# Norms between sub-layers: scale multiplied ahead of the statistics, shift added in the split, first gate slot cut by K

### What does this kernel compute?

```python
def rmsnorm(x, g):
    xf = x.astype(jnp.float32)
    y = xf * lax.rsqrt(jnp.mean(xf * xf, axis=-1, keepdims=True) + EPS)
    return (y * g.astype(jnp.float32)).astype(x.dtype)

# in each layer l (DEPTH = 2)
    h = rmsnorm(x, P['g_norm1'][l]) * (1 + scale1) + shift1
    ... = jnp.split(h @ P['w_in'][l], IN_SPLITS, axis=-1)     # four mixers, gates
    x = x + gate1 * (jnp.sum(gates * proj, axis=2) @ P['w_o'][l])
    h2 = rmsnorm(x, P['g_norm2'][l]) * (1 + scale2) + shift2
    f = swiglu(h2, w_g, w_u, w_d)          # layer 0: dense, D_FF = 3584
    f = moe_swiglu(h2, w_router, ...)      # layer 1: top 2 of 8 experts
    x = x + gate2 * f
```

### What was edited?

For norms 1, 2 and 3:

- the scale is multiplied into `xT` ahead of the reciprocal root (`norm_premix`), partly ahead of the last residual; after the reciprocal one multiplication for each pair of tiles is left (`norm_mix`);
- for norms 1 and 2 the shift is no longer added on its own: ScalarE adds it as the bias of the high part, VectorE adds it within the low part (`norm_shift_lo`), in pieces of 128x128; for norm 3 it is one addition for each pair;
- the residual and the square of the last two tiles are done one tile at a time; the last output half writes its last tile to another bank, and the last half of the down projection goes tile by tile;
- the first two weight pieces of the next slot are split ahead of the last residual;
- the first gate slot is cut by K like the `tok` slot: each of its four pieces takes two channel tiles of the input for all four output tiles;
- the second `ada` slot is loaded after the slot of the norm instead of ahead of it, and some `keep_busy` matmuls are gone.

```diff
@@ -223,15 +223,19 @@
     for l in range(DEPTH):
         h = 0
         for kind, i, n in MIXER:
-            for k in range(h, h + n):
-                slots += [("ada", a, c, 0) for a, c in ada_before("mix", l, k)]
-            slots.append((kind, l, i, n))
+            units = [("ada", a, c, 0) for k in range(h, h + n) for a, c in ada_before("mix", l, k)]
+            if l and h == 0:
+                slots += [units[0], (kind, l, i, n), units[1]]
+            else:
+                slots += units + [(kind, l, i, n)]
             h += n
         if l == 0:
             for j, (kind, c) in enumerate(FFN):
-                for k in (2 * j, 2 * j + 1):
-                    slots += [("ada", a, b, 0) for a, b in ada_before("ff", 0, k)]
-                slots.append((kind, 0, c, 2))
+                units = [("ada", a, b, 0) for k in (2 * j, 2 * j + 1) for a, b in ada_before("ff", 0, k)]
+                if j == 0:
+                    slots += [units[0], (kind, 0, c, 2), units[1]]
+                else:
+                    slots += units + [(kind, 0, c, 2)]
     return slots
...
@@ -497,7 +504,7 @@
                 k, w, part = 1, 1024, whole[:, n:n + 1, :]
             elif kind == "na_v":
                 k, w, part = 4, width, whole[:, 4 * n:4 * n + 4, :]
-            elif kind in ("tok", "na_qk"):
+            elif kind in ("tok", "na_qk") or kind == "gate" and i == 0:
                 k, w, part = 2, width, whole[:, 2 * n:2 * n + 2, :]
             else:
                 k, w, part = 8, P, whole[:, :, P * n:P * n + P]
@@ -740,6 +747,10 @@
 
                 act.activation(sq[:, 2 * p:2 * p + 2, :], xT[:, 2 * p:2 * p + 2, :], ACT.Square).then_inc(sq_done, 1)
 
+            def square_tile(j):
+
+                act.activation(sq[:, j, :], xT[:, j, :], ACT.Square).then_inc(sq_done, 1)
...
             def norm_hi(n):
 
+                if n:
+                    l, s = divmod(n, 2)
+                    for k in range(KT):
+                        if k % 2 == 0:
+                            act.wait_ge(hF_done, 4 * n + k // 2 + 1)
+                        for g in range(2):
+                            act.activation(hT_hi[:, k, TOK * g:TOK * g + TOK], hF[:, k, TOK * g:TOK * g + TOK],
+                                           ACT.Identity, bias=modT[:, l, 24 * s + k, g:g + 1]).then_inc(h_hi, 1)
+                    return
                     keep_vectors(3 if h == 14 else 2)
                 if h > M_O:
 
-                    for p in ((h - M_O - 1,) if h < M_HALVES - 1 else (2, 3)):
-                        act.wait_ge(wo_read, 4 * l + p + 1)
-                        square(p)
+                    act.wait_ge(wo_read, 5 * l + h - M_O)
+                    square(h - M_O - 1)
+                if h == M_HALVES - 1:
+                    for j in (6, 7):
+                        act.wait_ge(wo_read, 5 * l + j - 2)
+                        square_tile(j)
...
@@ -942,12 +969,14 @@
                     for a in units_before(H - 1):
                         keep_ada(a)
                 if n:
+                    hi(H, 0)
+                    hi(H, 1)
                     task(H - 1)
-                    hi(H, 0)
                     norm_root(n)
-                    hi(H, 1)
+                    hi(H + 1, 0)
+                    hi(H + 1, 1)
                 else:
-                    for c_ in range(2):
+                    for c_ in range(2) if not (H and norm_before(H - 1)) else ():
                         hi(H, c_)
@@ -1190,6 +1219,34 @@
                 link(stt(scaleT[:, s, k:k + count, :], modT[:, l, 24 * s + 8 + k:24 * s + 8 + k + count, :], 1.0,
                          vecT[:, l, at:at + count].unsqueeze(2).to_broadcast([P, count, 2]), ALU.add, ALU.mult))
 
+            def norm_premix(n, k):
+
+                s = n % 2
+                x, h = (t[:, k:k + 2, :].rearrange("p k (g t) -> p k g t", g=2) for t in (xT, hF))
+                return tt(h, x, scaleT[:, s, k:k + 2, :].unsqueeze(3).to_broadcast([P, 2, 2, TOK]), ALU.mult)
+
+            def norm_mix(k):
+
+                return tt(hF[:, k:k + 2, :], hF[:, k:k + 2, :], rstd.unsqueeze(1).to_broadcast([P, 2, NT]), ALU.mult)
+
+            def norm_shift(n, k):
+
+                l, s = divmod(n, 2)
+                h = hF[:, k:k + 2, :].rearrange("p k (g t) -> p k g t", g=2)
+                shift = modT[:, l, 24 * s + k:24 * s + k + 2, :]
+                return tt(h, h, shift.unsqueeze(3).to_broadcast([P, 2, 2, TOK]), ALU.add)
+
+            def norm_shift_lo(n, k):
+
+                l, s = divmod(n, 2)
+                for kk in (k, k + 1):
+                    for g in range(2):
+                        dve.wait_ge(h_hi, 4 + 16 * (n - 1) + 2 * kk + g + 1)
+                        ins = stt(hT_lo[:, kk, TOK * g:TOK * g + TOK], hF[:, kk, TOK * g:TOK * g + TOK],
+                                  modT[:, l, 24 * s + kk, g:g + 1],
+                                  hT_hi[:, kk, TOK * g:TOK * g + TOK].bitcast(F32), ALU.add, ALU.subtract)
+                ins.then_inc(h_lo, 1)
+
@@ -1215,23 +1272,46 @@
                 dve.wait_ge(sd_done, n + 1)
                 link(dve.reciprocal(rstd, rstd))
 
-            def norm_apply(n, H=None):
+            def norm_first_half(n, H):
 
                 norm_scale(n, 0, KT)
+                if n < 3:
+                    lo(H, 0)
+                    lo(H, 1)
+                if n % 2:
+                    dve.wait_ge(wo_read, 5 * (n // 2) + 3)
+                    for k in (0, 2, 4):
+                        norm_premix(n, k)
+
+            def norm_chain(n, H):
+
+                if n % 2:
+                    dve.wait_ge(wo_read, 5 * (n // 2) + 5)
+                    link(norm_premix(n, 6))
+                    norm_mean(n)
+                else:
+                    dve.wait_ge(ff_read, 5)
+                    for k in (0, 2, 4):
+                        norm_premix(n, k)
+                    norm_mean(n)
+                    link(norm_premix(n, 6))
                 norm_root_inverse(n)
-                link(norm_unit(0))
-                norm_modulate(n, 0)
+                if n == 3:
+                    link(norm_mix(0))
+                    for k in range(0, KT, 2):
+                        ins = norm_mix(k + 2) if k + 2 < KT else None
+                        norm_shift(n, k).then_inc(hF_done, 1)
+                        if ins is not None:
+                            link(ins)
+                    return
+                norm_mix(0).then_inc(hF_done, 1)
                 for k in range(0, KT, 2):
                     if k + 2 < KT:
-                        ins = norm_unit(k + 2)
-                        if n < 3:
-                            norm_lo(n, k)
-                            if k == 0:
-                                lo(H, 1)
-                        link(ins)
-                        norm_modulate(n, k + 2)
-                    elif n < 3:
-                        norm_lo(n, k)
+                        norm_mix(k + 2).then_inc(hF_done, 1)
+                    if k == KT - 2:
+                        lo(H + 1, 0)
+                    norm_shift_lo(n, k)
+                lo(H + 1, 1)
@@ -1519,14 +1599,17 @@
                             ALU.subtract).then_inc(merged_lo, 1)
                 if M_O <= h:
 
-                    dve.wait_ge(piece_used, 2 * (MIX[l][h] + 1))
                     for jj in range(2):
                         j = 2 * (h - M_O) + jj
+                        if h == M_HALVES - 1 or jj == 0:
+                            dve.wait_ge(piece_used, 2 * MIX[l][h] + (jj + 1 if h == M_HALVES - 1 else 2))
                         for g in range(2):
                             r = xT[:, j, TOK * g:TOK * g + TOK]
                             a = 256 * jj + TOK * g
-                            ins = stt(r, ps[:, h - M_O, a:a + TOK], modT[:, l, 16 + j, g:g + 1], r, ALU.mult, ALU.add)
-                    ins.then_inc(wo_read, 1)
+                            ins = stt(r, ps[:, 4 if j == KT - 1 else h - M_O, a:a + TOK], modT[:, l, 16 + j, g:g + 1],
+                                      r, ALU.mult, ALU.add)
+                        if h == M_HALVES - 1 or jj:
+                            ins.then_inc(wo_read, 1)
@@ -1556,7 +1639,7 @@
                             a = 256 * (j % 2) + TOK * g
                             ins = stt(r, ps[:, 4 + j // 2, a:a + TOK], modT[:, 0, 40 + j, g:g + 1], r,
                                       ALU.mult, ALU.add)
-                        if j % 2:
+                        if j % 2 or j == KT - 2:
                             ins.then_inc(ff_read, 1)
@@ -1572,20 +1655,19 @@
             for H in range(HALVES):
                 n = norm_before(H)
                 if H and not n:
-                    if H not in (MIX[0][8], MIX[1][8]):
+                    if H not in (MIX[0][8], MIX[1][8]) and not norm_before(H - 1):
                         for c_ in range(2):
                             lo(H, c_)
                     task(H - 1)
```

(84 more changed lines are left out.)

### Where does the old version spend its time?

One profiled execution on the slowest core, in us unless ns is written; L12 is line 12 of the kernel. 1 busy time (PEld: TensorE's weight loads), 2 busy tenths in 40 slices (PEclk: granted clock), 3 DMA queues, 4 the chain that ended last, 5 costly groups with the idle time before them and its releaser, 6 DMA issues.

```text
span 1725.0 us, 29424 instructions
## 1 busy us (share of the span) xinstructions
PE 1652.5 (96%) x12987; PEld 1058.9 (61%) x12987; DVE 705.6 (41%) x1079; ACT 554.1 (32%) x849; POOL 90.4 (5%) x105
## 2 busy tenths in 40 slices
PE   6999999999999999999999979999999998899998
PEld 4799988998999799998756323333333332333323
DVE  3578676544444667766886120101101002011111
ACT  3554534434333455553745111111011111111111
POOL 3110032000000010023000000000000000000000
PEclk9999999999999999999999989999999999999999
DMA  9564588677765454445788999999998999999996
GB/s 355 169 222 154 197 292 250 240 270 248 277 251 216 166 182 162 159 154 191 272 322 338 388 408 413 414 412 413 409 401 351 373 393 413 410 415 413 403 414 253
DMA packets 159456, 525.44 MB, mean 305 GB/s; under 512 B 5204, under 2 KB 11570, under 8 KB 152160
## 3 DMA queue, kind: packets, MB, share of 16 engines
q1 hardware_dynamic: 157088, 519.68, 78.5%
q0 software_dynamic: 2240, 3.88, 0.9%
HBM read 521.80 MB, written 1.74 MB: 303 GB/s over the span
## 4 chain that ended last, share of the span: by engine, by line
PE 77%; DVE 8%; DMA 7%; SPq 3%; ACT 2%; issue 2%; POOL 1%; ACTq 0%; DVEq 0%; POOLq 0%
PE ps L1828 12%; PE ps L1830 11%; PE ps L1829 11%; PE ps L2419 11%; PE ps L2329 9%; PE ps L2324 6%; DMA e_raw<-in_w_e_gate_dram 4%; SPq L603 3%; PE ps L2340 3%; PE ps L2316 2%; PE ps L1834 2%; DVE wlo L1161 2%; PE ps L1898 2%; PE ps L2256 2%; DMA raw<-in_w_in_dram 1%
## 5 line engine op out<-in xcount | busy, mean ns | idle before, releaser
L1828 PE MATMUL ps<-acts_hi,whi 128*128 128x256 f32 x1600 | 460.9, 288 | 11.7 <-DVE wlo L1161 4.6
L1829 PE MATMUL ps<-acts_lo,whi 128*128 128x256 f32 x1600 | 452.9, 283 | 0.0
L1830 PE MATMUL ps<-acts_hi,wlo 128*128 128x256 f32 x1600 | 452.8, 283 | 0.0
L1161 DVE TENSOR_TENSOR wlo<-raw,whi 128x1024 fp32r<-128x1024 f32 (+1 forms) x220 | 264.6, 1243 | 165.9 <-ACT whi L727 165.8
L1828 PEld LDWEIGHTS ps<-acts_hi,whi 128*128 128x128 f32 x1600 | 306.6, 192 | 31.0 <-issue 21.0
L1829 PEld LDWEIGHTS ps<-acts_lo,whi 128*128 128x128 f32 x1600 | 306.8, 192 | 0.8 <-issue 0.7
L1830 PEld LDWEIGHTS ps<-acts_hi,wlo 128*128 128x128 f32 x1600 | 306.7, 192 | 0.0
L727 ACT ACTIVATE whi<-raw 128x1024 fp32r<-128x1024 f32 (+1 forms) x220 | 219.6, 1049 | 58.3 <-DMA raw<-in_w_ff_gate_dram 23.9
L2324 PE MATMUL ps<-e_raw,KTt 128*32 128x512 f32 x384 | 167.5, 592 | 1.7 <-DMA e_raw<-in_w_e_gate_dram 1.3
L2329 PE MATMUL ps<-e_raw,KTt 128*32 128x512 f32 x1104 | 161.3, 593 | 0.0
L2419 PE MATMUL ps<-e_raw,QT 128*32 128x512 f32 x1040 | 146.7, 600 | 0.0
(11 more groups left out here) (351 smaller groups left out, 2232.8 us busy)
## 6 DMA issues: line engine op xcount, KB each, us to landing
e_raw<-in_w_e_down_dram SPq DMA_DIRECT2D x38, 2048.0 KB, 18.7
e_raw<-in_w_e_gate_dram SPq DMA_DIRECT2D x36, 2048.0 KB, 16.5
e_raw<-in_w_e_up_dram SPq DMA_DIRECT2D x34, 2048.0 KB, 19.3
raw<-in_w_ada_dram SPq DMA_DIRECT2D x24, 2048.0 KB, 7.9
raw<-in_w_in_dram SPq DMA_DIRECT2D x22, 2048.0 KB, 8.2
raw<-in_w_e_up_dram SPq DMA_DIRECT2D x22, 2048.0 KB, 14.4
raw<-in_w_e_gate_dram SPq DMA_DIRECT2D x20, 2048.0 KB, 17.6
raw<-in_w_e_down_dram SPq DMA_DIRECT2D x18, 2048.0 KB, 16.7
```

The lines of the kernel that those rows point to most:

```text
L1161: tt(w, part, h.bitcast(F32), ALU.subtract).then_inc(lo_piece, 1)
L1828: mm(out, a_hi, b_hi, start=start, stop=False, skip_group_check=shared)
L1829: mm(out, a_hi, b_lo, start=False, stop=False, skip_group_check=shared)
L1830: return mm(out, a_lo, b_hi, start=False, stop=stop, skip_group_check=shared)
```

### How fast was the old version?

| what | value |
|---|---|
| time, median of 3 runs (lowest to highest) | 1726.29 us (1726.11 to 1727.05) |
| the profiled execution's own time | 1726.84 us |
| its span in the profile | 1725.0 us |
| PE busy, share of the span | 1652.5 us, 96% |
| DVE busy | 705.6 us, 41% |
| ACT busy | 554.1 us, 32% |
| HBM traffic over the span | 303 GB/s |
| PE in the chain that ended last | 77% |
| DVE in that chain | 8% |
| DMA in that chain | 7% |
| granted clock of PE | 0.9 or more in all but one of 40 slices |

### Faster or slower?

Faster: a run takes 0.65% less time than it did.

The changed kernel takes 1715.37 us (median of 4 runs, 1713.43 to 1716.27) against 1726.2 us of the kernel before on the same chip (4 runs, 1725.0 to 1727.05). The ratio is 0.9935 with a 95% interval of 0.9923 to 0.9947, which is 11.2 us less (9.1 to 13.3). The forecast was 1710.5 us: the direction holds, the time lies 1.1 us inside the upper end of the stated range (1704.5 to 1716.5), and nearly a third of the forecast gain is missing.

The account below looks back on a forecast made before the run. TensorE's needed matmuls bound the dense part, with waits for VectorE's chain at norms 1 to 3. Gains 8.7 + 5.7 + 2 = 16.4 us, less a little for later loads, gave 1710.5 us, range 1704.5 to 1716.5.

Parts of the forecast that it names:

- the gain at 5.7 us: Norm 2: 6 us gained, less up to 0.5 us of new waits; entered in the sum as 5.7 us.
- The first half was to start 8.3 us behind the start of the sums: Norm 2, tok slot: first pair expected at 574.6 us, where the slot started at 577.09 before.
- The second half was to start 6.7 us after the first: Norm 2, tok slot: second half expected near 581.3 us, after the conditioning transposes, instead of 587.27.
- the shifts alone: Norm 2: without separate shifts, first pair at 574.6 us and second half near 581.3; gain 6 us.
- 6.9 us instead of 8.7: Norm 1: gain 8.7 us forecast, from an earlier first pair and later pairs every 1.8 us.
- one tile's residual, square and sum are left behind the last matmul: Norm 1: only this work follows the last output matmul, with weight splits out of the way.
- the reciprocal at 285.7 us and the first pair at 290.1: Norm 1: reciprocal instead of 287.51; then 1.75 us reciprocal, 0.69 multiplication, about 2 for eight split operations.
- nothing instead of 1.5 to 3 us: Norm 3: gain 1.5 to 3 us from an earlier reciprocal and shorter pairs; 2 us in the sum.
- router matmuls bound it: Norm 3: after the earlier reciprocal and shorter pairs, router matmuls bound it; gain still 1.5 to 3 us.
- a reciprocal 1.6 us earlier: Norm 3: reciprocal 1.6 us earlier than 817.41, part of the 1.5 to 3 us gain.
- What was saved does pass on: Dense part: time saved passes on whole, as expert loads are released by its end and by norm 3.
- The strongest way to the other side: Behind each norm: early splits delay residuals, idle TensorE gets 1.2 GHz some 8 us; near 1731 us; slower 0.02.

### Why was the prediction right in direction and too high in size?

**The main cause of the measured gain.** Ahead of norms 1 and 2 TensorE has nothing useful to do until the normed activations and the next slot's weights are split. The change shortens that wait from three sides, and the sides overlap. Lengths are compared by stage: a stage runs from the first sum matmul of a norm (`ps<-big,ones`, right behind the sub-layer's last useful matmul) to that of the next norm, and the last one from norm 3's sums to the first routing matmul. The stages gain 6.9 us at norm 1, 5.9 at norm 2 and nothing at norm 3, 12.7 us together.

The largest single part that was measured is the arithmetic. The scale is multiplied in ahead of the reciprocal root and the shift folded into the high and low parts, and a pair of channel tiles then costs VectorE 1.66 us (293.35 to 295.01) instead of 2.42. Two pairs of norm 1 in the kernel before:

```profile
294.60 0.69 DVE L1195 TENSOR_TENSOR big<-xT,big 128x512 f32<-128x512 f32 x1
...
297.02 0.68 DVE L1195 TENSOR_TENSOR big<-xT,big 128x512 f32<-128x512 f32 x1
```

Added alone to a kernel that has the one-tile residuals, the arithmetic took the median from 1725.03 to 1718.25 us, and 6.5 of the 12.7 us by stages. With it in place the early weight splits add 0.7 us at norm 1 and 2.1 at norm 2, the cut of the gate slot by K 2.2 us at norm 1. Taken out one at a time from the full change, the three cost only 3.7, 3.0 and 2.5 us: with one of them gone, the others still cover part of the same wait. For the same reason the arithmetic is not the cause by itself: splits and cut together, with the old arithmetic, gain 8.2 us over the kernel with the one-tile residuals. At norm 2, where the cut plays no part, the arithmetic alone brings 3.0 us and the splits alone 2.7. How splits and cut share at norm 1 without the arithmetic was not run, and the scale ahead of the reciprocal and the folded shift were not taken apart. The one-tile residuals and squares with the new order of the last down half and of the conditioning slot, all else as before, left the time as it was (ratio 1.0, 0.999 to 1.0009) and gained 0.9 us by stages.

**Norm 2: the size right, in part by luck.** The prediction put the gain at 5.7 us, from no separate shifts and the second half of the slot starting soon after the first; 5.9 us was measured. Two steps were off and cancel. The first half was to start 8.3 us behind the start of the sums and started 9.6 us behind (561.83 to 571.45): its first pair was ready at 570.7, and the fillers ran on. The second half was to start 6.7 us after the first and starts 5.5 us after it, with 10.2 before. So it comes 15.1 us behind the start of the sums, where 15.0 was forecast. The prediction named the shifts alone as the cause here. The early weight splits are worth about as much: with them undone, the second half waits 1.19 us for its weights and norm 2 loses 2.1 us.

**Norm 1: the mechanism right, the size too high, 6.9 us instead of 8.7.** The step that failed is "one tile's residual, square and sum are left behind the last matmul", with the reciprocal at 285.7 us and the first pair at 290.1, which is 3.5 and 7.9 us behind the last output matmul. The residual of one tile is indeed shorter (0.61 us instead of 1.12, with the one-tile residuals and little else), but that moved nothing. The sum did not shrink: TensorE runs all its sum matmuls after the last output matmul, 16 instructions in 3.61 us, because they come after it in its program. It was so before the change too, where VectorE had waited 2.33 us for them. So the mean still comes 3.7 us behind the last matmul, and the reciprocal 4.6 us behind it instead of 5.3; the 0.7 us are those of a weight split that no longer stands between the two. The Trainium skill, "PSUM — Partial Sum Buffer", section "Engine vs sequencer instructions", says that matmuls start and complete in program order; the trace agrees: the last residual was done at 285.5 us, and VectorE then, after one multiplication, stood idle 2.11 us for sums that end at 288.2. The first pair was ready at 293.4 us, 8.8 us behind the last output matmul.

On top of this come the six fillers (`keep_busy`, 12 instructions), to which the prediction gave no term: they ended at 294.25 us. With three of them norm 1 took 0.8 us less and norm 2 0.6 us less. Both misses are one list of TensorE's own work: sums 3.5, conditioning products 3.6 and fillers 2.5 us put the slot's earliest start 9.6 us behind the last output matmul (284.63 to 294.25), and there it started. The forecast was 7.9 us; the 1.7 us between are nearly all of the 1.8 us that norm 1 fell short.

**Norm 3: wrong, nothing instead of 1.5 to 3 us.** The prediction itself said that router matmuls bound it, and still counted a gain from a reciprocal 1.6 us earlier. That step failed: the reciprocal starts 4.64 us behind the start of the sums in the changed kernel (802.47 to 807.11) and started 4.62 us behind it before (812.79 to 817.41), as the sums come first in both. And TensorE's own work follows the last output matmul without a hole until the router's result, in the changed kernel:

```profile
802.47 3.61 PE L1991 MATMUL ps<-big,ones 128*128 128x256 f32 x16
805.92 1.91 PE L1916 MATMUL ps<-consts,xT 128*128 128x128 f32 x16
807.67 3.99 PE L2316 MATMUL ps<-consts,modT 128*128 128x128 f32 x32
811.59 1.03 PE L2322 MATMUL ps<-big,qk 128*8 128x256 f32 x4
812.55 0.66 PE L1916 MATMUL ps<-consts,big 128*128 128x128 f32 x4
...
817.19 1.23 PE L1916 MATMUL ps<-consts,big 128*128 128x128 f32 x6
818.26 1.46 PE L1924 MATMUL ps<-consts 128*128 128x256 f32 x6
820.03 0.39 PE L2340 MATMUL ps<-qk,consts 128*128 128x16 f32 x2 [0.31 <-DVE qk L1693]
```

The first router matmul (811.59) needs the first normed pair, which VectorE had ready at 810.9; before it was 821.83 and 821.1. The last two rows are fillers during VectorE's routing arithmetic and the routing itself, which waits 0.31 us for it, before as after. The stretch is 17.5 us in all eight kernels, with the old arithmetic (17.48 and 17.49) as with the new (17.56). VectorE did finish earlier (its first instruction behind the norm moved by 12.4 us while the router's result moved by 10.2), and nothing waited for it.

**What was saved does pass on.** The routing starts 10.2 us earlier and the span is 12.1 us shorter, so nothing was given back in the experts. The 1.9 us between the two are not shown to be the change's: from the first routing matmul to the end the eight profiles take 890.9 to 894.7 us.

**Not foreseen: about 2 us that are no part of the change.** The full stage gain is 12.7 us, but the changed kernel's profile entered norm 1 2.45 us late. Of that, 1.6 us are lost behind 45 us, where TensorE was granted 1.2 GHz for a stretch, and 0.6 us were there ahead of it. TensorE runs the same matmuls there in all kernels. Three of the eight profiles, that of before among them, do not have the low clock and enter norm 1 at 282.2 to 282.5 us; the other five enter it at 284.0 to 284.6. How many of the executions without a profile have it is not known, so neither is its share in the medians.

**The strongest way to the other side** was that TensorE would idle without its fillers and be granted 1.2 GHz behind each norm. The granted clock was 1.00 over all three norms, and over both norms with three more fillers gone. The early splits did not delay the norm either: at norm 1 the mean comes 3.7 us behind the start of the sums, as before.

### What carries over to other kernels?

When an engine waits at a hand-over, list what it does itself between its last useful instruction and the next one, fillers and sums included: a chain elsewhere that becomes shorter than this list brings nothing more. Parts that attack the same wait are to be tested added singly and removed singly; here the arithmetic was worth 6.5 us alone and 3.7 on top of the others, the only one of the three that was also added singly. For gains of a few us in 1,700, compare the lengths of stages between fixed marks in the traces, not whole times.

### What was not expected of the hardware?

The same code was granted full clock from 44 to 50 us in three profiles of eight (0.72 in the other five), with the same idle time of 2.17 us ahead of it in the two traces compared, and the loss was 1.6 us over 24 matmuls. The Trainium skill, "TensorE: Matmul & The Clock Gate", section "What's actually happening", says of a kernel's start that the number of matmuls at the lower clock varies between runs of one kernel. Here it is a fall in mid-run, 0.72 or 1.00, that varies between profiles of kernels with the same matmuls up to there. The runs do not show what decides it.

Fillers at a hand-over have a price as well as a use: 12 filler instructions that ended at 294.25 us held back an operand ready at 293.4, and half of them kept the granted clock at 1.00 just the same.
